# A two-layer decoder step on one core: last down units in halves, another order at four places

### What is the reference?

```python
for i in range(DEPTH):                       # 2 layers
    # layer 0: sparse attention over the keys that an indexer picks (top-k); layer 1: forgetting attention
    # both: 12 own heads and 4 heads on 256 memory tokens, one input projection, one output projection
    h = layer_norm(DN_ALPHA * h + mix @ w_o, g1, b1)
    h = layer_norm(DN_ALPHA * h + hier_moe(h, ...), g2, b2)

def hier_moe(h, ...):                        # top 1 of 4 groups, then top 2 of 4 experts in it
    hid = silu(einsum('nd,edf->nef', xt, w_gate)) * einsum('nd,edf->nef', xt, w_up)   # 16 experts, f = 512
    return einsum('nef,efd->nd', hid * gate, w_down)
```

### What does the change do?

1. **Last down units in halves** (`quad_loads`, `down`). Units 22 and 23 of every quad are loaded as four pieces of 1 MB: first columns of 22, first columns of 23, second columns of 22, second columns of 23. In the last half of `down(it, 1)` the products `j` = 0 wait for the first two pieces only (a new semaphore), `j` = 1 for all.
2. **Index units first** (`plan`). `ln` and the small loads that go with it are issued behind `qi` 0 and 1 instead of ahead of them.
3. **First slab chunk by chunk** (`slab`). In the first half of layer 1's first slab the loops are exchanged: for each chunk all 4 output blocks.
4. **Closing norm of layer 0** (`layer_norm` on VectorE). The second quarter is centred after the first is scaled, not before the reciprocal.
5. **Sums behind the scatter**. In the last quad of both layers the sums of chunks 0 to 11 run behind the scatter's 16 products.
6. Two semaphores are merged into others (`wblock_copied`, `sm_turned_copied`); the waits mean the same.

```diff
 def plan(layer):
-        u += [("x", 0, 3), ("x", 1, 1), ("x", 2, 1), ("x", 3, 1), ("kiwi", 0, 1), ("ln", 0, 4)]
-        u += [("qi", k, 1) for k in range(4)] + [("ik", 0, 16 * (NB - IK_EARLY))]
+        u += [("x", 0, 3), ("x", 1, 1), ("x", 2, 1), ("x", 3, 1), ("kiwi", 0, 1)]
+        u += [("qi", k, 1) for k in range(2)] + [("ln", 0, 4)] + [("qi", k, 1) for k in range(2, 4)] + [("ik", 0, 16 * (NB - IK_EARLY))]
...
 quad_loads:
-                        if k in (RING, RING + 1):
+                        if k in (RING, RING + 1, 23):
+                            continue
+                        if k == 22:
+                            for part in range(2):
+                                cols = slice(part * UNIT // 2, (part + 1) * UNIT // 2)
+                                for j in range(2):
+                                    t, _, done = moe_unit(layer, 22 + j, it)
+                                    sp.wait_ge(free(layer, t), done - 1)
+                                    w = wd[bass.ds(experts[2 + j], 1)].rearrange("a (g p j) f -> p (a g) (j f)", p=P, j=2)
+                                    sp.dma_start(ring[t][:, cols].rearrange("p (g f) -> p g f", g=1), w[:, 1:2, cols])\
+                                      .then_inc(full(layer, t) if part else S(f"first_half_l{layer}"), 16)
                             continue
...
 slab:
-                    for f in range(4):
-                        for c in range(8):
+                    for n in range(32):
+                            f, c = divmod(n, 8)
+                            if ready is not None and half == 0:
+                                c, f = divmod(n, 4)
...
 down:
+                        halves = (a, half) == (1, 1)
+                        if halves:
+                            pe.wait_ge(S(f"first_half_l{layer}"), it * 32 + 32)
+                        else:
+                            for slot, v in slots:
+                                pe.wait_ge(full(layer, slot), v)
                         for j in range(2):
+                            if halves and j == 1:
+                                for slot, v in slots:
+                                    pe.wait_ge(full(layer, slot), v)
...
 quad:
-                    scatter(it, 1, (lambda c: sums_beside(it, c)) if final_quad else gather_beside)
+                    scatter(it, 1, None if final_quad else gather_beside)
+                    if final_quad:
+                        part_sums(layer, it + 1, range(12))
...
 layer_norm, VectorE:
                 centre(0)
-                centre(1)
                 dve.wait_ge(S("ln_std"), k + 1)
                 link(dve.reciprocal(M.rstd, M.rstd))
                 scale(0)
-                scale(1)
-                for q in (2, 3):
+                for q in (1, 2, 3):
                     centre(q)
                     scale(q)
```

More of the change, by code:

```diff
@@ L672, in slab @@
                                            start=(half == 0 and c == 0), stop=(half == 1 and c == 7))
-                            if f == 3 and c == 7:
+                            if n == 31:
                                 leave(mm, layer, name, 2 * k + half)
-                            if beside and c % 4 == 3:
-                                beside(8 * half + 2 * f + c // 4)
+                            if beside and n % 4 == 3:
+                                beside(8 * half + n // 4)
             def natural(src, nh, t, col=T):
@@ L764, in indexer @@
                 pe.wait_ge(S("lnp_copied"), 1)
-                pe.wait_ge(S("wblock_copied"), 1)
+                pe.wait_ge(S("wblock"), 2)
                 def prompt_step(n, bank):
@@ L1067, in fold @@
                     if x == 0:
-                        pe.wait_ge(S("sm_turned_copied"), layer + 1)
+                        pe.wait_ge(S("sm_turned"), 2 * layer + 2)
                     if x < NB:
@@ L1400, in down @@
                         slots = [moe_unit(layer, 12 * a + 8 + 2 * half + s, it)[0:2] for s in range(2)]
-                        for slot, v in slots:
-                            pe.wait_ge(full(layer, slot), v)
+                        halves = (a, half) == (1, 1)
[4 more added lines that the diff above has]
+                                pe.wait_ge(full(layer, slot), v)
                         for j in range(2):
+                            if halves and j == 1:
+                                for slot, v in slots:
+                                    pe.wait_ge(full(layer, slot), v)
                             for q in range(4):
@@ L1413, in down @@
                                     mm.then_inc(sm("down_ready"), 1)
-                def sums_beside(it, c):
-                    if c in (9, 12, 15):
-                        part_sums(layer, it + 1, range(4 * (c // 3 - 3), 4 * (c // 3 - 2)))
                 def scatter(it, a, beside=None):
@@ L1698, in attention @@
                     if n == 1:
-                        act.wait_ge(S("sm_turned"), layer + 1)
-                        copy(a.PTm, B[5][:, 0:64]).then_inc(S("sm_turned_copied"), 1)
+                        act.wait_ge(S("sm_turned"), 2 * layer + 1)
+                        copy(a.PTm, B[5][:, 0:64]).then_inc(S("sm_turned"), 1)
                     if 2 <= n <= len(ITEMS) + 1:
@@ L2490, in _ @@
                     dve.wait_ge(S("wblock"), 1)
-                    dve.tensor_tensor(a.Wb, B[3][:, 0:NB], cst("own16"), ALU.mult).then_inc(S("wblock_copied"), 1)
+                    dve.tensor_tensor(a.Wb, B[3][:, 0:NB], cst("own16"), ALU.mult).then_inc(S("wblock"), 1)
                     prompt_index(a)
```

### What does the profiler show before the change?

The page is one execution under the profiler, slowest core; times in us unless marked ns, Lnnn a source line. Parts: engine busy times, 40 slices in busy tenths (PEclk is TensorE's granted clock), DMA queues, the critical chain, the costliest instruction groups (busy, mean ns, idle before and its releaser), DMA issues.

```text
span 2260.9 us, 32279 instructions
## 1 busy us (share of the span) xinstructions
PE 2184.6 (97%) x12529; PEld 1352.7 (60%) x12529; DVE 661.5 (29%) x1225; ACT 485.4 (21%) x1106; POOL 4.3 (0%) x10
## 2 busy tenths in 40 slices
PE   8999999999999999999799999999999999999998
PEld 7778875678744434353488886645887434443434
DVE  0239961611652222222400010033017512222223
ACT  1221016410421101011300206633104201111112
POOL 0000000000000000000000000000000000000000
PEclk9999999999999999999899999998999999999998
DMA  9733558794269999999855457998642799999992
GB/s 268 232 144 117 196 156 260 215 356 149 80 278 424 415 423 413 429 414 429 306 158 157 181 170 260 359 343 290 224 149 75 315 427 422 429 419 423 414 428 105
DMA packets 211549, 647.34 MB, mean 286 GB/s; under 512 B 55144, under 2 KB 88697, under 8 KB 183905
## 3 DMA queue, kind: packets, MB, share of 16 engines
q1 hardware_dynamic: 178369, 637.39, 73.1%
q10 hardware_dynamic: 33056, 8.27, 1.8%
HBM read 639.62 MB, written 5.96 MB: 286 GB/s over the span
## 4 chain that ended last, share of the span: by engine, by line
PE 85%; DMA 11%; ACT 2%; DVE 1%; SPq 1%; issue 1%; ACTq 0%; DVEq 0%
PE bank L669 22%; PE bank L1367 14%; PE bank L1166 10%; PE bank L1407 8%; DMA ring<-in_w_down 6%; PE bank L1426 6%; PE bank L903 4%; DMA ring<-in_w_up 4%; PE bank L1340 4%; PE bank L913 2%; PE bank L1043 2%; PE bank L1024 1%; ACT arena L1512 1%; PE bank L990 1%; PE bank L1250 1%; PE bank L958 1%
## 5 line engine op out<-in xcount | busy, mean ns | idle before, releaser
L1367 PE MATMUL bank<-ring,AT 128*64 128x512 f32 x2048 | 457.5, 596 | 13.6 <-DMA ring<-in_w_up 10.5
L1512 ACT ACTIVATE arena<-bank 128x512 f32<-128x512 f32 (+5 forms) x519 | 255.7, 540 | 826.4 <-PE bank L669 230.4
L669 PE MATMUL bank<-X,ring 128*128 128x264 f32 x1664 | 386.5, 390 | 9.1 <-ACT X L1762 7.5
L669 PEld LDWEIGHTS bank<-X,ring 128*128 128x128 f32 x1664 | 312.8, 191 | 67.6 <-issue 14.6
L1367 PEld LDWEIGHTS bank<-ring,AT 128*64 128x64 f32 x2048 | 142.3, 137 | 289.3 <-issue 271.9
L1407 PE MATMUL bank<-ring,arena 128*64 128x512 f32 x1024 | 228.7, 601 | 28.3 <-DMA ring<-in_w_down 14.5
L1166 PE MATMUL bank<-AT,ring 128*128 128x264 f32 x1024 | 233.1, 391 | 0.0
L2427 DVE TENSOR_TENSOR X<-bank,X 128x264 f32<-128x264 f32 x256 | 110.6, 432 | 380.5 <-PE bank L1426 378.6
L1166 PEld LDWEIGHTS bank<-AT,ring 128*128 128x128 f32 x1024 | 197.1, 193 | 34.3
L1407 PEld LDWEIGHTS bank<-ring,arena 128*64 128x64 f32 x1024 | 77.8, 138 | 168.9 <-issue 166.1
L1426 PE MATMUL bank<-arena 128*128 128x264 f32 x512 | 139.9, 403 | 0.0
(11 more groups left out here) (342 smaller groups left out, 1396.5 us busy)
## 6 DMA issues: line engine op xcount, KB each, us to landing
ring<-in_w_gate SPq DMA_DIRECT2D x64, 2048.0 KB, 16.6
ring<-in_w_down SPq DMA_DIRECT2D x64, 2048.0 KB, 14.1
ring<-in_w_up SPq DMA_DIRECT2D x48, 2048.0 KB, 15.4
ring<-in_w_o SPq DMA_DIRECT2D x16, 2048.0 KB, 12.4
ring<-in_w_up SPq DMA_DIRECT2D x32, 1024.0 KB, 7.6
ring<-in_cache_b_k SPq DMA_DIRECT2D x128, 256.0 KB, 4.2
ring<-in_cache_b_v SPq DMA_DIRECT2D x128, 256.0 KB, 5.0
ring<-in_w_in_a SPq DMA_DIRECT2D x14, 2048.0 KB, 15.2
```

Source lines behind the costliest of these rows:

```text
L669: mm = pe.matmul(B[4 * (g % 2) + f][:, 0:n_tok], u[:, c * 512 + f * P:c * 512 + (f + 1) * P], src[8 * half + c][:, 0:n_tok], start=(half = ...
L1367: mm = pe.matmul(B[bank][64 * s:64 * s + 64, :], M.xsT[:, at:at + 64], ring[slots[s][0]][:, c * FE:(c + 1) * FE], start=(half == 0 and c = ...
L1512: return act.activation(out, in_, ACT.Copy, scale=scale)
```

### How fast was the old version?

| | us |
|---|---|
| timed runs, median of 3 | 2253.13 |
| lowest and highest | 2250.18 and 2256.31 |
| profiled execution | 2262.7 |
| its span, first to last instruction | 2260.9 |
| TensorE busy in the span | 2184.6 (97%) |
| VectorE, ScalarE busy | 661.5, 485.4 |
| bytes moved | 647.34 MB, mean 286 GB/s |

### What was predicted before the run?

TensorE sets the time nearly everywhere, sharing that with the DMA queue in the expert stages. Terms 4.63 + 4.44 - 0.6 + 0.8 + 1.27 + 1.6 = 12.1 us off 2253.1 give 2241.0 us, range 2234 to 2249.

### Faster or slower?

Faster: a run takes 0.59% less time than it did.

| | before | after |
|---|---|---|
| median of 9 timed runs | 2250.92 us | 2237.96 us |
| lowest and highest | 2246.57, 2256.31 | 2234.10, 2244.38 |
| ratio, with 95% interval | | 0.9941 (0.9931 to 0.9951) |
| profiled execution | 2262.7 | 2234.1 |

The change makes the kernel 13.3 us faster (11.0 to 15.5); the medians differ by 13.0. The forecast was 12.1 us less than a median of three runs, 2253.1, so 2241.0 us; over all nine runs that median is 2250.9. The two profiled executions are 28.6 us apart, more than twice what the timed runs show. So the reading has to split what the edits did from what differs between any two executions.

The account below looks back on a forecast made before the run.

Parts of the forecast that it names:

- Ends: Last down product of each layer: units loaded in halves remove the wait and slow clock, gaining 4.63 and 4.44 us.
- The margin: Last down product: the last piece must land by 1092.66 and 2217.92; 0.5 and 0.8 us to spare.
- Pieces in the queue: DMA queue, all eight quads: 8 KB rows cost 0.2 us a quad; 0.6 us loss taken for the six others.
- The rival by which each piece pays a time of its own: DMA queue: fixed price F paid 16 times, 2266 us, slower; decides from F = 0.8 us; chance 0.08.
- Sums: Scatter in each layer's last quad: sums put behind it gain 0.4 us a layer, 0.8 in all.
- The hidden cost that the term's bound allowed for: Scatter: if VectorE's adds hold it up, up to 3 x 1.03 us exposed; term bounded at -0.4 to +3 per layer.
- Norm: Closing norm of layer 0: reciprocal no longer behind the second centring, so TensorE's first product comes 1.27 us earlier.
- Loop order: Layer 1's first slab: exchanging the loops costed at nothing, up to 0.4 us gain; old order still enough.
- Start: Kernel start: index unit issued 3.7 us earlier, removing TensorE's wait after `kiwi`; gain 1.6 us, between 0 and that.
- Sum: Whole kernel: all terms total 12.1 us, taken off the 2253.1 median to give 2241.0 us.
- Clock at the close: End of kernel: lower clock from 2246 on may begin earlier or later, about 2 us either way in every case.
- Given back: Rival: a DMA-led stretch of layer 1 swallows layer 0's gains, leaving 3.6 us, 2249.5; chance 0.13.

### Why was the prediction right, and where its numbers were off?

- **Ends.** Reckoned 4.63 and 4.44 us, of which 3.08 and 2.75 are wait and 1.55 and 1.69 are clock. Over the traces it is 4.2 us a layer. The mechanism held: no gap, two halves back to back. The margin was as thin as said: in layer 0 three of the six kernels with halves start `j` = 1 late, by 0.15 to 0.4 us. The size is a little under the sum because the lower clock came behind 10 of 14 such gaps; the forecast took it as given from one execution.
- **Pieces in the queue.** Reckoned 0.2 us for the four pieces of a quad, from 419 GB/s against 428; layer 1's last quad shows 0.14. Whether the six inner quads pay it, 0 to 0.8 us in all for the 0.6 reckoned, the runs can't tell. The rival by which each piece pays a time of its own falls as far as it would have mattered: it needed 0.8 us a piece, and the traces leave some 0.07. The Trainium skill's 341 GB/s for a transfer of 1 MB ("DMA: Bandwidth & Descriptors", bandwidth) would make it 2.5 us a quad, the prediction's estimate from that page. For 1 MB pieces behind one another in a full queue it doesn't hold; the measurement decides.
- **Sums.** Reckoned 0.43 a layer, measured 0.67. The term was mis-sized, about evenly at two places: scatter in one stretch goes at 0.458 us a product and not 0.465 (0.11 us over sixteen), and the sums behind it run a little faster than the pair of rows that gave their rate. The hidden cost that the term's bound allowed for did not occur.
- **Norm.** Reckoned 1.27, measured 1.29.
- **Loop order.** Reckoned nothing, measured nothing, but for another reason. The prediction had chunks 4 to 7 ready 1.2 us behind TensorE's start and called the old order good enough. But the second scaling alone ends 2.54 us behind the first, and TensorE starts 0.8 us behind the first: that is 1.75 us, and with ScalarE's part chunk 4 was done 2.39 us behind TensorE's start. At the upper clock level the fifth product starts at 1.85 us, too early for it. The old order had no wait because the slab ran at the lower level, on which the prediction did not count here: the right answer was luck.
- **Start.** Reckoned 1.6, the upper end of its range; the traces show 1.4 to 2.5 by how late the unit comes in the old order, 1.8 on the mean.
- **Sum.** 2 x 4.2 + 2 x 0.67 + 1.29 + 1.8 = 12.8 us from the traces, less 0 to 0.8 for the pieces, against 12.1 reckoned, 13.0 by the medians and 13.3 (11.0 to 15.5) by the ratio. The misses of single terms nearly cancelled: more from the sums and the start, against less from the ends. Of the 3.0 us between 2241.0 and the measured 2238.0, 2.2 are the base, a median of three runs.
- **Clock at the close.** Named as about 2 us either way; the close of the profile before was 3.1 to 4.85 us longer than any other. The forecast said that none of the 9.6 us between the profiled execution and the median lay at a place costed. That is not so: a third to a half lay in the close, and the two falls of the clock at the ends, 3.2 us, are in the profile in full but came behind only 10 of 14 gaps. To subtract the sum from the median and not from the profile was what kept the forecast near; the two profiles differ by 28.6 us, more than twice the sum.
- **Given back.** If layer 1 swallowed layer 0's gains, only the end of layer 1 would count, some 5 us; 13.3 with a lower bound of 11.0 rules that out for the whole. For the norm and the start by themselves the times are too coarse.

### What carries over to other kernels?

Where an engine waits at the end of a streamed stage for the last transfer, order the last pieces by what the engine reads first, and cut them where it can start: the gain is the wait, up to the work that can be moved under it. Here two more transfers cost the full queue 0.14 us, and the gain was 4.2. Where a wait for another engine can't be removed, unused products in it can keep TensorE's clock up, as they did here in both kernels that had them, but only where it is truly idle; elsewhere they cost what they take. And judge edits of a few microseconds by stage lengths that repeat to 0.02 us, not by the difference of two whole profiles.

### What did the runs show of the hardware that was not expected?

- Two executions of nearly the same program had 45 and 68 us at TensorE's lower clock level (mean granted clock 0.990 and 0.985). The same close took 19.1 or 23.9 us.
- The closing products had no idle time above 0.07 us ahead of them, and the clock fell all the same: it was 0.50 in 2246 to 2252 with TensorE shown busy throughout. Among the products ahead of them are small ones (`128*8`, `2*8` and `1*8` in the trace, so on 8 columns of the array). The changed kernel has the same ones and ran them and the close at full clock (1.00 in 2212 to 2222). What decides it was not tried.
- Cutting two 2 MB transfers into four of 1 MB or eight of 512 KB, behind one another in a full queue, moved the arrival of the last byte by little: 9.84, 9.99 and 10.26 us from one pair of units to the next.
- Behind a gap of 2.7 to 3.2 us the clock fell ten times and did not four times, in the same code: 8.42 to 8.78 us for the 32 records, or 7.09.
